# Attention weights turned by transposing transfers instead of TensorE products, from the fifth stage on

## The edit

From stage 4 on, `turn` is a transposing transfer on the SyncE queue: it reads `Pq` of a block and writes it into the first half of `PT`. It is issued after the ring load that follows each fourth route step. VectorE then masks from that half into the second half, and after that the first half in place. The mask and the product with the values stand one step later (`o`), the product of the last block at the second step of the next query projection instead of the first, and the two halves are multiplied in the other order. ScalarE waits for the transfer of block `j - 2` before it overwrites `Pq`. Stages 0 to 3 are as before.

```diff
+EARLY = 4
...
+    d_pk = [sem("d_pk%d" % i) for i in range(2)]
...
-    def attn_at(i):
+    def attn_at(s, i):
-        pv = [j for j in range(4) if 4 * j + 8 == i]
-        turn = [j for j in range(4) if 4 * j + 6 == i]
+        o = 0 if s < EARLY else 1
+        pv = [j for j in range(4) if 4 * j + 8 + o == i]
+        turn = [j for j in range(4) if 4 * j + 6 + o == i]
         norm = [j for j in range(4) if 4 * j + 3 == i]
         sc = [(j, c) for j in range(4) for c in range(4) if 4 * j - 1 + c == i]
         return pv, turn, norm, sc
+    def p_turned(s, j):
+        return d_pk[j % 2], 16 * (2 * (s - EARLY) + j // 2 + 1)
+    def last_pv(s):
+        return "q", 0 if s < EARLY else 1
...
-            for kb in range(2):
-                w.wait_ge(*pt_ev(s, 2 * j + kb))
+            first = 0 if s < EARLY else 1
+            for n, kb in enumerate((first, 1 - first)):
+                w.wait_ge(*pt_ev(s, 2 * j + n))
...
-            for j in turns:
-                turn(s, j)
+            if s < EARLY:
+                for j in turns:
+                    turn(s, j)
...
+            if s >= EARLY and j > 1:
+                w.wait_ge(*p_turned(s, j - 2))
+            elif s > EARLY:
+                w.wait_ge(*p_turned(s - 1, j + 2))
...
+        def mask_turned(s, j):
+            w.wait_ge(*p_turned(s, j))
+            for n, kb in enumerate((1, 0)):
+                if n == 1:
+                    w.wait_ge(*pt_ev(s, 2 * j))
+                e.tensor_tensor(out=PT[:, j % 2, kb, :, :], in0=PT[:, j % 2, 0, :, :],
+                                in1=tri[:, kb, :].unsqueeze(1).to_broadcast([128, 8, 128]),
+                                op=ALU.mult).then_inc(pt_ev.sem)
...
+        def turn(s, j):
+            w.wait_ge(*pn_ev(s, 2 * j + 1))
+            w.wait_ge(*(pv_mm(s, j - 2) if j > 1 else pv_mm(s - 1, j + 2)))
+            e.dma_start_transpose(out=PT[:, j % 2, 0, :, :],
+                                  in_=Pq[:, j % 2, :, :].rearrange("p h k -> p (h k)")).then_inc(d_pk[j % 2], 16)
...
                 if i % 4 == 3:
                     load((S_RA + i // 4, s))
+                    if s >= EARLY:
+                        turn(s, i // 4)
```

More of the change, by code:

```diff
@@ L557, in pv @@
                                  PT[:, j % 2, kb, hk * 4:hk * 4 + 4, :].rearrange("p c k -> p (c k)"),
-                                 start=kb == 0, stop=kb == 1)
+                                 start=n == 0, stop=n == 1)
             i.then_inc(pv_mm.sem)
         def attn(s, i):
-            pvs, turns, _, scs = attn_at(i)
+            pvs, turns, _, scs = attn_at(s, i)
             for j in pvs:
                 pv(s, j)
-            for j in turns:
-                turn(s, j)
+            if s < EARLY:
+                for j in turns:
+                    turn(s, j)
             for j, c in scs:
@@ L592, in extra @@
                 sgu_consts(1)
-            if here == ("q", 0):
+            if here == last_pv(s):
                 pv(s, 3)
@@ L712, in attn @@
         def attn(s, i):
-            _, _, norms, scs = attn_at(i)
+            _, _, norms, scs = attn_at(s, i)
             for j in norms:
@@ L945, in attn @@
             l = stages[s][1]
-            pvs, turns, norms, scs = attn_at(i)
+            pvs, turns, norms, scs = attn_at(s, i)
             for j in pvs:
@@ L949, in attn @@
             for j in turns:
[L950 to L957, removed]
+                if s < EARLY:
+                    mask(s, j)
+                else:
+                    mask_turned(s, j)
             for j in norms:
@@ L969, in attn, with mask @@
                 scores(s, j, c)
+        def mask(s, j):
+            w.wait_ge(*tu_mm(s, j))
+            w.wait_ge(msk_ev.sem, MSK_TRI)
+            if s == 0:
+                w.wait_ge(*kept(slabs.at[0, S_VB]))
+            for kb in range(2):
+                e.tensor_tensor(out=PT[:, j % 2, kb, :, :], in0=psP.rearrange("p (h k) -> p h k", h=8),
+                                in1=tri[:, kb, :].unsqueeze(1).to_broadcast([128, 8, 128]),
[6 more added lines that the diff above has]
+                e.tensor_tensor(out=PT[:, j % 2, kb, :, :], in0=PT[:, j % 2, 0, :, :],
+                                in1=tri[:, kb, :].unsqueeze(1).to_broadcast([128, 8, 128]),
+                                op=ALU.mult).then_inc(pt_ev.sem)
         def weigh(s, j):
@@ L1250, in attn @@
         def attn(s, i):
-            for j in attn_at(i)[2]:
+            for j in attn_at(s, i)[2]:
                 q = j % 2
```

## The program it belongs to

```python
    scores = jnp.where(valid[None, :, None, None], scores, neg)
    m = jnp.maximum(jnp.max(scores, axis=-1, keepdims=True), sink)
    p = jnp.exp(scores - m)
    denom = jnp.sum(p, axis=-1, keepdims=True) + jnp.exp(sink - m)
    probs = (p / denom).astype(vv.dtype)
    out = jnp.einsum('bnhgqk,bnkhd->bnqhgd', probs, vv)
```

## Baseline

| quantity | before |
|---|---|
| median of 3 runs | 3574.7 us (3507.68 to 4122.53) |
| profiled execution, its own time | 3511.34 us |
| span of its slowest core | 3509.8 us |
| TensorE products busy | 3405.4 us (97%) |
| VectorE busy | 2433.0 us (69%) |
| ScalarE busy | 1758.2 us (50%) |
| GpSimd busy | 1093.0 us (31%) |
| SyncE's transfers, share of 16 DMA engines | 45.0% |
| chain that ended last, share of TensorE | 77% |

### Its profile

One profiled execution on the slowest core, in us unless ns is written; L12 is line 12 of the kernel. 1 busy time (PEld: TensorE's weight loads), 2 busy tenths in 40 slices (PEclk: granted clock), 3 DMA queues, 4 the chain that ended last, 5 costly groups with the idle time before them and its releaser, 6 DMA issues.

```text
span 3509.8 us, 61606 instructions; the slowest of 8 cores (3497.8 to 3509.8 us)
## 1 busy us (share of the span) xinstructions
PE 3405.4 (97%) x18320; PEld 1595.6 (45%) x18320; DVE 2433.0 (69%) x5217; ACT 1758.2 (50%) x4003; POOL 1093.0 (31%) x1050
## 2 busy tenths in 40 slices
PE   5999999999999999999999999999999999999997
PEld 2444444444444444444444444444444444444443
DVE  3576767766777677776667766776766777667677
ACT  4555454554445654445544545544455444555443
POOL 1243242223331333322333313233323333132343
PEclk9999999999999999999999999999999999999999
DMA  9868853544534445543465344553445534455342
GB/s 181 195 185 169 235 193 129 179 147 168 198 139 163 143 165 197 164 149 138 154 202 185 130 148 151 193 186 138 151 147 178 192 139 154 147 175 192 139 144 103
DMA packets 97092, 577.75 MB, mean 165 GB/s; under 512 B 11010, under 2 KB 11266, under 8 KB 41348
## 3 DMA queue, kind: packets, MB, share of 16 engines
q1 hardware_dynamic: 92020, 545.04, 45.0%
q0 software_dynamic: 4032, 28.31, 5.3%
q10 hardware_dynamic: 720, 0.46, 0.1%
HBM read 540.22 MB, written 61.87 MB: 172 GB/s over the span
## 4 chain that ended last, share of the span: by engine, by line
PE 77%; DVE 8%; issue 6%; ACT 4%; POOL 4%; DMA 1%; DVEq 0%; ACTq 0%; SPq 0%; POOLq 0%
PE ps L440 40%; PE ps L582 11%; PE ps L494 10%; PE ps L508 5%; PE ps L533 3%; PE ps L451 2%; PE ps L556 2%; PE ps L480 2%; POOL xres L1213 1%; PE ps L544 1%; DVE gbT L923 1%; POOL xres L1215 1%; DVE tRa L987 1%; DMA xbf<-bs 1%; ACT Pq L709 1%
## 5 line engine op out<-in xcount | busy, mean ns | idle before, releaser
L440 PE MATMUL ps<-xT,ring 128*128 128x512 bf16 x8016 | 1854.5, 380 | 10.3 <-DVE tRa L987 4.4
L440 PEld LDWEIGHTS ps<-xT,ring 128*128 128x128 bf16 x8016 | 775.1, 98 | 929.1 <-issue 53.4
L1257 POOL TENSOR_TENSOR Pq<-Pq,rcp 128x512 bf16<-128x512 bf16 x256 | 261.3, 1041 | 1384.4 <-DVE rcp L967 1384.4
L709 ACT ACTIVATE Pq<-ps,nmx 128x128 bf16<-128x128 f32 x1024 | 372.8, 376 | 315.5 <-DVE nmx L941 314.5
L494 PE MATMUL ps<-ring,tRb 128*128 128x512 bf16 x2016 | 441.8, 379 | 2.1 <-DVE tRb L990 1.9
L1215 POOL TENSOR_TENSOR xres<-xres,gb 128x512 f32<-128x512 f32 x264 | 340.0, 1288 | 38.1 <-POOL xres L1213 0.4
L1213 POOL TENSOR_TENSOR xres<-xres,gb 128x512 f32<-128x512 f32 x264 | 343.7, 1302 | 0.0
L494 PEld LDWEIGHTS ps<-ring,tRb 128*128 128x128 bf16 x2016 | 195.4, 98 | 234.1 <-issue 8.9
L642 ACT ACTIVATE xres<-xres,sm_p 128x1024 f32<-128x1024 f32 (+1 forms) x129 | 155.5, 1218 | 247.2 <-DVE sm_p L847 214.4
L582 PE MATMUL ps<-gbT,ring 128*128 128x512 bf16 x1024 | 257.9, 381 | 0.0
L938 DVE TENSOR_REDUCE nmx<-ps 128x2 f32<-128x256 f32 x512 | 217.6, 425 | 53.2 <-DVE ps L934 0.5
(11 more groups left out here) (132 smaller groups left out, 3991.9 us busy)
## 6 DMA issues: line engine op xcount, KB each, us to landing
ring<-ws SPq DMA_DIRECT2D x376, 1024.0 KB, 5.3
xres<-x SPq DMA_DIRECT2D x64, 512.0 KB, 8.3
y<-xres SPq DMA_DIRECT2D x60, 512.0 KB, 7.5
stg<-x SPq DMA_DIRECT2D x56, 512.0 KB, 6.3
ring<-wpk POOLq DMA_DIRECT2D x18, 1024.0 KB, 17.6
ws<-ring SPq DMA_DIRECT2D x18, 1024.0 KB, 14.9
ring<-ws SPq DMA_DIRECT2D x29, 512.0 KB, 3.6
gb<-wpk POOLq DMA_DIRECT2D x3, 1024.0 KB, 12.4
```

The source lines that it names most:

```text
L440: i = e.matmul(ps[b][:], sl[:, kc, col * 128:(col + 1) * 128], xT[:, kc, :], start=kc == 0, stop=kc == 7)
L709: e.activation(out=Pq[:, q, hk * 4 + c, :], in_=o[:, hk, 1, :], func=AF.Exp, scale=0.125, bias=nmx[:, q, i:i + 1], accum_out=den[:, q, i:i ...
L1257: e.tensor_tensor(out=p, in0=p, in1=r.unsqueeze(2).to_broadcast([128, 4, 128]), op=ALU.mult).then_inc(pn_ev.sem)
```

## Timing with the edit

The edit saved 0.87% of the run time.

| quantity | before | after |
|---|---|---|
| median of 5 runs | 3574.7 us | 3527.32 us |
| undisturbed executions | 3506.22, 3507.68 (profiled 3511.34) | 3475.68 (profiled), 3476.85, 3477.24 |
| ratio, disturbed executions left out | 1 | 0.9913, 95% interval 0.9885 to 0.9942 |
| span of the slowest core | 3509.8 us | 3473.8 us |
| mean of the eight spans | 3504.7 us | 3466.6 us |

By the ratio the change is 0.87% faster, 0.0087 x 3508 = 30 us, with an interval of some 10 us to either side.

The account below looks back on a forecast made before the run. The prediction took TensorE to bound the kernel, busy 97% of the span. From undisturbed runs at 3508 to 3511 us, a 50 us gain gave about 3460; 10 us for late turns made 3470 us, range 3445 to 3630.

Parts of the forecast that it names:

- 112 x 0.45 = 50 us: On TensorE's stream: removing 112 of 128 turns, each holding the stream for 0.45 us, gains 50 us.
- About 10 us for turns that come late: Loss added to the sum of about 3460 us for late turns: 10 us, which gives 3470.
- the time of a plain 256 KB transfer: Landing of the turned weights: a plain 256 KB transfer takes 2.1 us, and a transposing one at that pace fits.
- the slack: Between GpSimd's end and VectorE's later mask: a transfer has some 5 us before VectorE stands still.
- the scores: What VectorE still has to feed besides masking; no size given.
- I count no change there: VectorE's two masks, 1.29 us before, read on-chip memory instead of the accumulator: no change in time counted.
- The later step of the mask: VectorE masks one step later, at about 1835.4, after the product group of 1.89 us; no gain counted for it.
- The strongest way to the other side: Transposing transfer takes about 8 us; VectorE stops 3 us each turn, TensorE loses 168 us: about 3630; slower by over 2%: 0.35.
- The number itself: Forecast time of the whole kernel: 3470 us, range 3445 to 3630; within 2% had chance 0.55.
- the base: Undisturbed runs of the kernel before, at 3508 to 3511 us, from which the forecast was summed.

## Looking back

### Why the prediction was right in its direction and wrong in its terms

The main cause of the measured gain is the one that was predicted: 112 turns of eight products leave the stream of the engine that bounds the kernel. With the later steps, but the turn kept on TensorE, the kernel took 3498.6 to 3502.5 us; with the turn left out and the same steps, 3450.4 to 3451.1 us. The products are therefore worth 51 us. The prediction had 112 x 0.45 = 50 us, read from the distance between the first product of a turn and the next instruction (0.45 us) and not from the busy time of a group (78.4 us for 1024 products, 0.61 us each turn), which contains overlap. With the products put back beside the transfers the time was 1.0003 of the kernel before, so the whole gain goes with them. That step is worth 32 to 35 us and not 51, for the terms depend on each other: with the products in the stream VectorE waited for 22 transfers (14.8 us), without them for 37 (28.9 us), and the transfers cost 11 us instead of 26 to 30.

The measured gain is 30 us (ratio 0.9913). Taken in this order it is made up of 10 us for the later step, plus 51 us for the products, minus 30 us for what the transfers give back; each is uncertain by 6 to 13 us, and by the times themselves the last is 26 us. The forecast was 50 - 10 = 40 us. That it came within 10 us of the gain is in part luck: a gain that was not counted stands against a loss that was 16 to 20 us too small.

- "About 10 us for turns that come late" was the term that failed: it measured 26 to 30 us. With the 112 transfers issued but waited for by no mask the kernel took 3449.9 to 3454.3 us, as without any transfer; the change takes 3476 to 3477 us. So the cost is not traffic or issue but VectorE's path. Some 16 to 20 us of it are the wait for the landing: with a landing buffer of its own, where the masks need no order, the kernel still took 3464.4 to 3469.3 us, with 38.1 us of VectorE's waits for transfers. Both numbers behind the term were off. The prediction took the time of a plain 256 KB transfer, 2.1 us, which comes from seven stores in the last 20 us of the kernel; a transposing one took 3.1 us in the median and up to 4.9. And the slack was not some 5 us. It was read from one block, on the premise that VectorE masks after TensorE's product group; but VectorE masks as soon as it is done with the maxima before. In that same block it masked 3.67 us after GpSimd's end (1812.81 to 1816.48 in the kernel after), and in 28 of its 37 waits it came 2.3 to 3.0 us after the issue, when the quickest transfer took 3.0.
- How a wait of VectorE reaches TensorE was not followed. Only the scores were named. The path that the trace shows goes through ScalarE: a late mask delays the sinks' term of the denominator, for which ScalarE waited 1.8 us before and 36.7 after (2.1 with no transfer); ScalarE works in order and evicts the turned input x after it, and TensorE waits for the only bank through which it turns x (8.9 us of such waits before, 18.1 after, 7.7 with no transfer). This path makes 10 us of the cost; another 11 us lie in TensorE's busy time, 3355.6 us against 3344.4 with no transfer for the same products, and their cause stays open.
- "I count no change there", said of the masks, was wrong as well: the two masks of a block, the second in place over the first one's source, must now run one after the other with a wait between them, 1.49 us a pair instead of 1.29. With the source elsewhere the pair takes 1.29 again and the time falls by about 9 us, likely rather than certainly, as the two intervals overlap.
- The later step of the mask was read as a mere shift. It is a gain of its own: alone, with nothing turned by transfer, it made the kernel 10 us faster (3498.6 to 3502.5 us; ratio 0.9972, interval 0.9955 to 0.9989). VectorE used to stand idle until ScalarE had done the exponential of the sinks, 216.5 us in all, and for the products of the turn, 22.4 us; with the later step 132.1 and 1.0 us are left. How this shortens TensorE's stream the traces do not show.
- The strongest way to the other side, 8 us for a transfer in small pieces and 3630 us, didn't come: there are 118,272 more packets under 512 B (129,282 against 11,010), but 3.1 us to the landing.
- The number itself, 3470 us, was added up from a base of 3508 to 3511 us and meant 40 us, or 1.1%; measured from that base it came to 3476 to 3477. Beside the median of 3574.7 us before, the same number reads as a gain of 2.9%, which no term of the sum supports. The step that failed there is the base: a change that was summed as a difference has to be told as one.

With the mask of blocks 0 to 2 one more step later, VectorE waited for no transfer any more, and the kernel was 46 us slower than the change (3522.1 to 3522.4 us). VectorE's waits for the exponential of the sinks were back at 221.8 us, and the masks ran beside GpSimd's scaling, where a pair took 2.36 us instead of 1.49; what each of the two cost was not parted.

### What to carry to other kernels

When work moves from the bounding engine to a transfer, price the removal by the distance between instructions in the stream, and then look for who waits for the landing, in which order that engine works, and which later instruction of the bounding engine hangs on it two engines further. Test it by issuing the transfer with nobody waiting for its result: here that parted no cost of traffic that could be measured from 26 to 30 us of waiting in one run. And when a step is moved to make room for a latency, time the move alone, because it can gain or lose as much as the latency does.

### What the runs showed of the hardware that was not expected

A transposing transfer of 256 KB between on-chip buffers landed 3.1 us after its issue in the median (3.0 to 4.9), and its instruction held the SyncE queue for 1.22 us where that of a load held it for 0.32. The Trainium skill, page "Advanced Engine Details and Errata", section "X-Bar Transpose (TRN2)", has such transfers as fast as plain ones. The trace has 3.1 us against 2.1 for plain stores of that size, which ran another way and at the quiet end of the kernel, so no run here tests it. The Trainium skill, page "VectorE: DVE Perf Modes", section "The three transpose paths", has 1309 ns for one 128x128 piece of bf16; eight pieces in one transfer took 3.1 us here, not eight times that.

With the mask one step later still, masks ran at the same time as GpSimd's scaling and got longer: 2.13 and 2.36 us instead of 1.49 for a pair of masks, and in the first case 2.56 instead of 2.04 for GpSimd's pair. The Trainium skill, page "SBUF — State Buffer", section "SBUF: two separate sides", says that GpSimd and a VectorE instruction with two inputs in SBUF share a pair of ports, which one holds for its whole instruction while the other waits. The rows agree: in the first case the first mask kept 0.68 us, GpSimd's second instruction took 1.56 instead of 1.04, and the second mask 1.34; in the second case GpSimd kept its 2.04 us and the first mask took 1.56.

One long wait of TensorE cost more than itself. In the kernel after, a group of eight products ran behind a wait of 1.98 us, and took 3.56 us where its neighbour took 1.89 (timeline):

```profile
1805.02 0.38 PE L545 MATMUL ps<-kpad,qT 128*128 128x512 bf16 x1 [1.98 <-ACT Pq L727]
1805.60 3.56 PE L452 MATMUL ps<-xT,ring 128*128 128x512 bf16 x8 [0.20 <-ACT tRa L824]
```

The granted clock in these stretches of 5 us (busy us of PE, PEld, DVE, ACT, POOL with counts, granted clock, DMA share, GB/s):

```profile
1800.00:1805.00 5.00, 3.04 (x15) 1.18 (x13) 4.36 (x12) 2.21 (x6) 0.00 (x0) 1.00 0.28 115
1805.00:1810.00 5.00, 4.78 (x14) 1.77 (x15) 1.35 (x5) 4.45 (x17) 0.00 (x0) 0.66 0.00 0
1810.00:1815.00 5.00, 5.00 (x25) 2.25 (x23) 3.31 (x11) 3.02 (x13) 2.04 (x2) 1.00 0.85 237
```

A clock of 0.66 over the stretch is a mixture of the level of 2.4 GHz and that of 1.2: behind the wait TensorE worked part of the time at half speed. Such a place is in the kernel before too (a wait of 1.94 us, and a clock of 0.69 in a stretch behind it), so by itself it explains no part of the change.
